# VectorE sums every conditioning chunk of both mixers; GpSimd sums none of them ahead in the dense stage

## The diff under test

VectorE sums all sixteen chunks 8 to 23 in the mixer of each layer. In layer 1 seven halves stand beside the first projections and nine in attention steps 0 to 6, as layer 0 had them. The halves of chunk 23 go to step 14, and the four before them move one step up at most. TensorE's direct product of chunk 23 goes, and so does GpSimd's summing of chunks 8 to 15 of layer 1.

```diff
@@ the schedule
-LAST_ADA = 23
-EARLY = tuple(range(8, 16))
-            9: (21, 22), 10: (23,), 11: (24,), 12: (25, 26), 13: (27,), 14: (28, 29)}
+            9: (21, 22), 10: (23,), 11: (24, 25), 12: (26, 27), 13: (28, 29), 14: (30, 31)}
@@ TensorE
-                def ada_direct(acc, n, i):
-
-                    for half in range(2):
-                        h = ada_place(i, half)
-                        pe.wait_ge(ada_full[h % 2], 16 * (l * (ADA_HALVES // 2) + h // 2 + 1))
-                        for j in range(2):
-                            for k in range(4):
-                                ins = mm(acc[:, 2 * n + j:2 * n + j + 1], ada_raw[:, h % 2, k, j * 128:(j + 1) * 128],
-                                         cond[:, 4 * half + k:4 * half + k + 1], start=half == 0 and j == 0 and k == 0,
-                                         stop=half == 1 and k == 3, skip_group_check=True)
-                        ins.then_inc(ada_summed, 1)
...
+                        r = int(name[4:])
+                        pe.wait_ge(ada_summed, l * ADA_HALVES + 8 * (r + 1))
+                        ada(acc, [(n, ada_sum[:, 4 * (r % 2) + n, :]) for n in range(4)])
@@ VectorE
-                    if l > 0 and h == 2 * len(EARLY):
-                        dve.wait_ge(ada_full[1], 16 * (l * (ADA_HALVES // 2) + h // 2 + 1))
+                    if l > 0 and h == 0:
+                        dve.wait_ge(ada_full[1], 16 * (l * (ADA_HALVES // 2) + 1))
...
-                        if l < 1 and name in ADA_BESIDE:
+                        if name in ADA_BESIDE:
                             ada_half(ADA_BESIDE.index(name))
...
                     for h in ADA_STEP.get(t, ()):
-                        if l < 1 or h >= 2 * len(EARLY):
-                            ada_half(h)
+                        ada_half(h)
@@ GpSimd
-                if l > 0:
-                    load_ada(2 * len(EARLY), 1, 1)
-                    load_ada(2 * len(EARLY) + 1, 1, 1)
-                for i in range(16, 24):
+                for i in range(8, 24):
                     mixer_ada(i)
...
-                    for i in EARLY:
-                        if i == EARLY[5]:
-                            pool.wait_ge(h_split, 12)
-                        for half in range(2):
-                            sum_ada(i, half, ada_early[:, i - EARLY[0], :], 1)
-                            if ada_place(i, half) + 2 < 2 * len(EARLY):
-                                load_ada(ada_place(i, half) + 2, 1, 1)
```

More of the change, by code:

```diff
@@ L853, in unit @@
                         acc = wait_acc_free(pe, name, l)
[L854 to L863, removed]
-                            if l > 0:
-                                ada(acc, [(n, ada_early[:, at[n], :]) for n in by_pool])
-                        else:
-                            ada(acc, [(n, ada_sum[:, at[n], :]) for n in by_pool])
+                        r = int(name[4:])
+                        pe.wait_ge(ada_summed, l * ADA_HALVES + 8 * (r + 1))
+                        ada(acc, [(n, ada_sum[:, 4 * (r % 2) + n, :]) for n in range(4)])
                     elif name == "lam":
@@ L2454, in _ @@
                     carry(pool)
-                    for i in EARLY:
-                        mixer_ada(i)
-                    pool.sem_clear(pool_order)
                 step_no[0] = 0
-                if l > 0:
-                    load_ada(2 * len(EARLY), 1, 1)
-                    load_ada(2 * len(EARLY) + 1, 1, 1)
-                for i in range(16, 24):
+                for i in range(8, 24):
                     mixer_ada(i)
```

## The computation

```python
cond = jax.nn.silu(c)
for l in range(2):
    mod = (cond @ ada_w[l] + ada_b[l])[:, None, :]          # (1024) @ (1024, 6144)
    sh1, sc1, g1, sh2, sc2, g2 = jnp.split(mod, 6, axis=-1)
    h = _rmsnorm(x, norm1_g[l]) * (1.0 + sc1) + sh1
    x = x + g1 * _hybrid_mixer(h, ...)                       # four attention branches, gates, projection
    h = _rmsnorm(x, norm2_g[l]) * (1.0 + sc2) + sh2
    x = x + g2 * (_swiglu(h, ...) if l == 0 else _moe(h, ...))
return _rmsnorm(x, final_norm_g)
```

## Baseline

| | before |
|---|---|
| time, median of 3 runs | 1794.75 us (1793.52 to 1800.62) |
| profiled execution, its own time | 1800.73 us |
| its span | 1798.9 us |
| PE / DVE / ACT / POOL busy | 1718.8 / 1518.8 / 1137.9 / 271.9 us |
| slo split (L418, 128x1024) from 100 to 200 us | 1218 ns each |
| the same from 350 to 600 us | 2156 ns each |
| POOL busy from 350 to 600 us, in slices of 50 us | 41.31, 44.60, 43.85, 44.41, 38.89 us |
| PE busy in the same slices | 48.51, 50.00, 50.00, 48.71, 44.62 us |
| memory traffic from 900 us on | 365 to 398 GB/s in most slices |

### One profiled run, no edit

One profiled execution on the slowest core, in us unless ns is written; L12 is line 12 of the kernel. 1 busy time (PEld: TensorE's weight loads), 2 busy tenths in 40 slices (PEclk: granted clock), 3 DMA queues, 4 the chain that ended last, 5 costly groups with the idle time before them and its releaser, 6 DMA issues.

```text
span 1798.9 us, 26018 instructions
## 1 busy us (share of the span) xinstructions
PE 1718.8 (96%) x10124; PEld 1487.5 (83%) x10124; DVE 1518.8 (84%) x1490; ACT 1137.9 (63%) x1150; POOL 271.9 (15%) x213
## 2 busy tenths in 40 slices
PE   6999998999999999999999999999999999999997
PEld 6879898899998788988787778877788777888775
DVE  7769966798989579846899998999989989999995
ACT  3555443444434655433788887888878878788884
POOL 0100102188888201111000000000000000000000
PEclk7999999999999899989999999999999999999999
DMA  9646653378766446734699999999999999999992
GB/s 333 227 141 201 211 184 130 121 262 271 261 208 200 140 122 197 223 117 141 237 390 398 398 398 396 371 398 397 398 396 365 398 398 397 396 363 398 398 396 100
DMA packets 252702, 516.09 MB, mean 287 GB/s; under 512 B 16082, under 2 KB 103196, under 8 KB 238236
## 3 DMA queue, kind: packets, MB, share of 16 engines
q1 hardware_dynamic: 240582, 472.10, 72.1%
q0 software_dynamic: 11520, 41.95, 6.9%
q10 hardware_dynamic: 470, 0.31, 0.1%
HBM read 513.00 MB, written 1.05 MB: 286 GB/s over the span
## 4 chain that ended last, share of the span: by engine, by line
PE 65%; DVE 15%; DMA 11%; issue 5%; ACT 3%; SPq 1%; POOL 0%; DVEq 0%; ACTq 0%; POOLq 0%
PE ps L731 46%; DMA raw_more<-in_moe_w 7%; DVE elo L2202 6%; PE ps L723 3%; PE ps L724 3%; DVE slo L418 3%; DMA raw<-in_moe_w 2%; PE ps L1026 2%; PE ps L1228 2%; PE ps L1081 1%; DMA gates<-in_ada_w 1%; PE ps L1210 1%; ACT ehi L1643 1%; PE ps L798 1%; PE ps L1286 1%
## 5 line engine op out<-in xcount | busy, mean ns | idle before, releaser
L2202 DVE TENSOR_TENSOR elo<-raw_more,ehi 128x2048 fp32r<-128x2048 f32 x192 | 432.1, 2285 | 8.0 <-ACT ehi L1643 5.9
L1643 ACT CAST ehi<-raw_more 128x2048 fp32r<-128x2048 f32 x192 | 365.6, 1914 | 81.8 <-DMA raw_more<-in_moe_w 46.8
L731 PE MATMUL ps<-hh,shi 128*128 128x256 f32 x1264 | 366.6, 290 | 13.2 <-DVE slo L418 6.7
L731 PE MATMUL ps<-hl,shi 128*128 128x256 f32 x1264 | 358.6, 284 | 0.0
L731 PE MATMUL ps<-hh,slo 128*128 128x256 f32 x1264 | 358.4, 284 | 0.0
L418 DVE TENSOR_TENSOR slo<-raw,shi 128x1024 fp32r<-128x1024 f32 (+1 forms) x210 | 319.1, 1563 | 42.6 <-ACT shi L409 42.3
L2202 DVE TENSOR_TENSOR elo<-raw,ehi 128x2048 fp32r<-128x2048 f32 x144 | 325.0, 2285 | 11.3 <-PE ps L731 4.8
L1643 ACT CAST ehi<-raw 128x2048 fp32r<-128x2048 f32 x144 | 273.9, 1909 | 55.0 <-DMA raw<-in_moe_w 33.0
L409 ACT CAST shi<-raw 128x1024 fp32r<-128x1024 f32 (+1 forms) x210 | 207.1, 1023 | 104.8 <-PE ps L731 92.5
L731 PEld LDWEIGHTS ps<-hh,shi 128*128 128x128 f32 x1264 | 244.4, 193 | 26.4 <-issue 14.9
L731 PEld LDWEIGHTS ps<-hl,shi 128*128 128x128 f32 x1264 | 244.2, 193 | 0.3
(11 more groups left out here) (345 smaller groups left out, 2925.4 us busy)
## 6 DMA issues: line engine op xcount, KB each, us to landing
raw_more<-in_moe_w SPq DMA_DIRECT2D x192, 1024.0 KB, 12.6
raw<-in_moe_w SPq DMA_DIRECT2D x144, 1024.0 KB, 12.7
raw<-in_w_in SPq DMA_DIRECT2D x50, 1024.0 KB, 5.2
ada_raw<-in_ada_w POOLq DMA_DIRECT2D x80, 512.0 KB, 4.7
raw<-in_ffn_w SPq DMA_DIRECT2D x33, 1024.0 KB, 5.4
raw<-in_w_branch SPq DMA_DIRECT2D x8, 1024.0 KB, 4.9
raw<-in_w_out SPq DMA_DIRECT2D x8, 1024.0 KB, 5.2
raw<-in_ada_w SPq DMA_DIRECT2D x4, 1024.0 KB, 10.1
```

Source lines behind the costliest of these rows:

```text
L731: ins = mm(outp, lhs, rhs, start=first and n == 0, stop=last and n == 2, skip_group_check=True)
L1643: act.copy(ehi[:, n % EHI, :], raw_at(n % ERAW)).then_inc(e_hi, 1)
L2202: TT(elo[:, n % ELO, :], raw_at(n % ERAW), ehi[:, n % EHI, :].bitcast(f32), ALU.subtract) \
```

## Expected

TensorE was taken to set the pace in both mixers, with VectorE mostly carrying the chain around the change of layers. The terms -6.6 - 6 + 1.5 summed to -11 us, giving 1784 us, within 1776 to 1793.

## Timing with the edit

Run time went down by 0.96%.

The changed kernel takes 1781.98 us (median of 7 runs, 1772.17 to 1788.39) where the kernel before takes 1795.28 us (7 runs, 1793.52 to 1800.62). The ratio is 0.9904, with a 95% interval from 0.9880 to 0.9927. Run again later beside another set of runs of the kernel before, it took 1776.12 us against 1794.87 us, a ratio of 0.9891 (0.9872 to 0.9910). The gain is 13 to 19 us.

A forecast was written before the change was run, and what follows sets the result against it.

The forecast's parts named there:

- the direct product's time on TensorE: At adar3 in both mixers: 32 matmuls of chunk 23 leave the chain, 3.3 us a layer, 6.6 us in all.
- What was won ahead of the expert stage: Expert stage: it streams weights from memory, so time won before it should shift its start and end alike.
- GpSimd's slowing of VectorE at the change of layers: Around 524 to 600 us: without GpSimd's work beside it, VectorE's operations get faster; 6 us counted as won.
- the 2.5 us for two slow splits of weights and the smaller operations at the end of the dense stage: Near the layer change: splits lose 2.5 us, smaller operations about 2 us, within the 6 us counted.
- The work added to VectorE in layer 1: Layer 1 mixer: 18 halves of four operations, about 34 us, mostly fit in VectorE's idle time.
- a stall on loads: VectorE's halves: one may wait for its load, issued only when the same place was summed; 1.5 us added.

## Looking back

### Why the prediction was right, and where it wasn't

The forecast was 1784 us, and 1781.98 us was measured; in a second set of runs the changed kernel took 1776.12 us, the very edge of the range. The main term of the sum was right, others were too large, and one gain was left out.

**The largest cause of the gain that was isolated is the direct product's time on TensorE: 6.1 us of the 13 to 19 us.** TensorE is busy 96% of the span and sets the pace of both mixers. The prediction took 6.6 us off for two layers. The traces show 3.46 us of 32 instructions removed and four instructions (0.42 us, by 1.68 us for sixteen) added per layer, 6.1 us in all. With chunk 23 alone moved to VectorE, the kernel was 7.5 us faster (4 to 11). When matmuls of the same length were added to the changed kernel, 11 to 13 us were lost (give or take 5), the same within that noise for one-column and for wide ones. Matmuls of twice the length cost 10 to 13 us in the wide form. With the time lost to a lowered clock taken off (busy time times what the granted clock lacked, an estimate), the two mixers took 552.5 us in the trace of the kernel before, and 543.7 and 545.9 us in the two traces of the changed one. That is 7 to 9 us less, and the direct product is most of it. This step held. What was won ahead of the expert stage also reached the end, as predicted: from the norm ahead of it to the final norm it took 936.6 us before and 936.0 us after.

**GpSimd's slowing of VectorE at the change of layers** was right in mechanism and too large in size: 6 us predicted, at most 2.9 us found. From the last update of x in layer 0 to the scale with which the mixer of layer 1 begins it took 15.2 us before and 14.0 us with chunk 23 moved alone, both with GpSimd at work, and 12.3 us in every trace in which GpSimd had no work there. With GpSimd at work in its first half only, it took 12.4 us. The term that was too large was the 2.5 us for two slow splits of weights and the smaller operations at the end of the dense stage. With GpSimd kept at work through the dense stage and the first half of the change, dense stage and change together took 201.9 us, as against 201.5 and 204.6 us in two traces without that work. With the early sums in place they took 206.0 and 207.5 us. These ranges lie too near each other, with 3 us between two traces of one kernel, to say whether anything was won in the dense stage, or whether the early chunks' loads had cost something there. The "SBUF: two separate sides" section of the Trainium skill's page "SBUF — State Buffer" says that a VectorE operation with two SBUF inputs and a GpSimd operation that reads SBUF exclude each other, the second waiting for the whole of the first. The trace agrees: a VectorE product of 32x2 elements lasted 1.92 us beside a GpSimd operation of 1.91 us that began with it, and 0.15 us without one, while the addition with one input from PSUM took 685 ns in both kernels.

**The work added to VectorE in layer 1** was right: 18 halves of a chunk, some 34 us of operations, hardly cost time. The first projections took 43.3 us instead of 42.2, at a granted clock of 0.96 instead of 1.00. VectorE was busy 33.3 us there instead of 38.7, since the halves add less than GpSimd had cost the other operations. The way from there to the end of the last chunks' sums took 5.7 us less, 3.4 us of which are the direct product, with 18.6 us more busy time on VectorE. The prediction added 1.5 us for a stall on loads. VectorE waited 4.3 us for them in the whole kernel, 1.6 us of it in layer 1, and no loss of TensorE's time by it was found. With the early sums alone moved, the kernel was 6.5 us faster (3 to 9), so that part was no loss either.

**What the prediction left out is the clock.** Its sum had no term for it. Over all their runs the mean granted clock was 0.9784 to 0.9788 for the kernel before and 0.9813 and 0.9837 for the changed kernel in two sets; times the span that is, as an estimate, 5 to 9 us of the 13 to 19 us gained, as much as the direct product's own time. In the two mixers TensorE lost 28 us to it in the trace of before and 15 and 16 us in the two traces of the changed kernel, though the trace of before is one of its slower executions and overstates the difference. My theory was that the direct product's one-column matmuls cause it, because the clock fell to 0.53 behind them in before and stayed at 1.00 in after. The runs don't bear it out. Moved alone, chunk 23 raised the mean clock by 0.0005 only, and the fall came 10 us later, to 0.57. The early sums alone raised it by 0.0018. Added to the changed kernel, as many one-column instructions lowered it by 0.0036 and the wide ones by 0.0010, but the two took the same time. A part of the clock's gain may still be theirs. Which idle gap or stretch lifts the clock is not shown, and the noise is too large to say that the two parts together lift it less than the whole.

So the closeness of the forecast is in part luck. Its terms for work came to 11 us where some 9 us were found, and the clock, which it didn't have, gave the rest.

### What to carry to other kernels

Where TensorE sets the pace, a few microseconds of matrix work with one-column results are worth moving to an engine with gaps, even if they cost that engine more: 6.1 us left TensorE for 7.6 us of VectorE work (four halves of about 1.9 us) that fitted in its gaps. An engine that slows its neighbour is harmless where the neighbour is ahead: with weight splits of 2112 ns the dense stage and the change of layers took 201.9 us, where two traces without that work have 201.5 and 204.6. It costs time where the neighbour is the chain, as at the change of layers (15.2 us against 12.3), so look at the single operations there and not at the mean. And look at the granted clock of all runs, not of one trace: a fall that is gone behind the changed line may have moved (here by 10 us), and the profiled pair here differed by 25.8 us where the medians differ by 13.

### What the hardware showed that was not expected

TensorE's clock fell to half while the engine was counted as busy without a gap: 4.00 of 4.00 us at 0.50, at the end of a row of 64 one-column instructions and right behind it. With wide matmuls of the same total length it stayed at 1.00 there, and the kernel was 0.9% faster; over 12 runs each the mean clock was 0.9751 and 0.9832. At half that number the one-column and the wide form took the same time. The Trainium skill's page "TensorE: Matmul & The Clock Gate" (Part 1, "What's actually happening") ties the gate to how busy the engine has been. By the busy time that this profile counts, that is not what decided here: the form did, one column or 256, and with it the number of instructions. The clock fell elsewhere too, as from 112 to 116 us in the changed kernel (0.60, with TensorE busy for all of the 4 us); what brings those falls on was not tested.
